# Gates' sigmoid written to PSUM, squares and copies of the embedding stage reordered, a norm sum moved

## Chip, cores, metric

One core of one Trainium2 chip. The metric is the device time of one execution in microseconds, the median of several runs. Engines are TensorE (PE), VectorE (DVE), ScalarE (ACT), GpSimd (POOL) and SyncE (SP, which only issues DMAs).

## What is computed

A two-layer hybrid encoder step in float32 over 544 tokens (512 of a prompt, 32 sampled), width 1024. Of each layer, cut to what matters here:

```python
x = x + concat([o_a, o_b, o_c, o_d]) @ w_out          # o_* from rmsnorm(x) @ w_in
x = x + square(relu(rmsnorm(x, norm_mlp) @ mlp_w1)) @ mlp_w2
x = x + (pl @ ple_w_proj) * sigmoid(rmsnorm(x, norm_ple) @ ple_w_gate)
# after both layers: y = rmsnorm(x, norm_final)
def rmsnorm(x, g): return x * rsqrt(mean(x * x) + 1e-6) * g
```

`pl` is a per-layer input of width 256. The change touches the end of the MLP, the last of the three lines, and the start of the next layer's input projection.

## The kernel before

x stays in SBUF, transposed: 8 tiles of 128 channels by 544 tokens. A matmul takes 128x128 weights and 272 tokens, so a product writes two PSUM banks. For precision every operand is split into a high part and a rest, and each product is three matmuls (high x high, high x rest, rest x high). Weights come in units of 128x1024 by DMA into a few raw buffers (SP, `load_unit`); ACT copies the high part (`high`, L904), POOL subtracts for the rest (`rest`, L782; `pair_rest`, L794), and the rest's completion (`lo_done`) is what PE waits for. Of the activations, ACT writes x times the norm's gain as high part (`norm_high`, L973) and DVE the rest (`norm_split`, L1263). The norm's sum of squares runs beside it: ACT squares a tile of x (`square_x`, L979) into one of two buffers, POOL adds it to a running sum (`add_square`, L811 and L814), PE sums over channels with a matrix of ones (`sum_x`, L1738), and ACT forms the inverse root by a logarithm and an exponential (`inv_rms`, L984). `square_x(m)` waits until sum m - 2 is done, as it writes into the buffer of square m - 2. As the products are linear, the inverse root is multiplied in only when a product leaves PSUM.

Each engine runs its own instructions in the order written, with semaphores between them. That order is written out by hand for every engine in loops over the same steps.

The MLP has 4 groups. The second half of a group is 4 pairs (p = 0 to 3) of 7 products each (A11, S1, S2, S4, S3, A12, A22), a fast matrix scheme with sums of weights and activations. Products go round through the 4 banks of `psum_t`; each waits until the product four before it was added to x by DVE (L1607 to L1619). In the last group the tiles of x become final pair by pair, so that norm copies, squares, sums and splits for the embedding norm (phase 2) are spread over the pairs. `norms` (L1574) says behind which product DVE splits which tile.

The embedding stage has 8 output tiles m: four embedding products (ple 0 to 3, two of the 8 channel tiles deep), gates 0 to 3, ple 4 to 7, gates 4 to 7, all through the two slots of `psum_p`. ACT copies a ple product to `ple_out` (`copy_ple`, L932); the product two later waits for that copy. A gate product is multiplied by rms (DVE L1720), goes through the sigmoid in place (ACT L1224, tile `rope_in` or `squares` by turns), is multiplied by its ple tile (DVE L1712) and added to x (L1713). Between these ACT copies weights for gates to come and for the next layer, and makes squares (phase 3) and next-layer norm copies; DVE splits the tile before.

Layer two begins with units one and two of the input projection (`first_units`, L1773): 7 of 8 channel tiles of each, then the last of both, which waits for the last tile of x. Then `sum_x` of the norm. ACT at that point copies the weight of unit three (which needs unit one finished), then makes the inverse root; DVE can take unit one out of PSUM only then (L1280), and PE can begin unit three only after that.

Of the kernel before, what the change touches and what calls it, by code (L numbers as in the profile page):

```python
# [20 lines left out]
ALU = mybir.AluOpType  # L21
# [310 lines left out]
def build(nc, w_units, w_kv, params, consts, x_t, p_t, conv_state, ckv_cache, kpe_cache, k_cache, v_cache,  # L332
          s_state, sconv_state, y_t, gdn_s_p, gdn_s_s, conv_p, conv_s, swa_k_p, swa_k_s, swa_v_p, swa_v_s,
          ckv_p, ckv_s, kpe_p, kpe_s, sconv_p, sconv_s):
    with ExitStack() as ctx:
# [256 lines left out]
        def slot(l, o):  # L592

            return o % 2 if o < N_PRE else 0 if o < N_IN else (o - U_OUT) % 2

        def out_of(l, o):


            if o == U_OUT + 1:
                return pt[:, 2:4, 0:HALF]  # L600
            b = slot(l, o)
            return pp[:, 2 * b:2 * b + 2, 0:HALF]
# [166 lines left out]
        def _(pool):  # L769
# [72 lines left out]
            for l in range(DEPTH):  # L842
# [19 lines left out]
                for g in range(GROUPS):  # L862
                    rest_of(l, due(g, 0, 2 * KT))
                    for p in range(PAIRS):

                        ahead = 1 if p == PAIRS - 1 else 4
                        rest_of(l, due(g, 2 * KT + 7 * p, ahead))
                        if g == GROUPS - 1 and p:
                            add_square(l, 2, 2 * p - 2)
                            if p < PAIRS - 1:  # L870
                                add_square(l, 2, 2 * p - 1)
                        rest_of(l, due(g, 2 * KT + 7 * p + ahead, 7 - ahead))
                add_square(l, 2, KT - 3)
                add_square(l, 2, KT - 2)
                add_square(l, 2, KT - 1)
                u = U_PLE + SPLIT
# [16 lines left out]
        def _(act):  # L893
# [199 lines left out]
            for l in range(DEPTH):  # L1093
# [76 lines left out]
                for g in range(GROUPS):  # L1170
# [20 lines left out]
                    for p in range(PAIRS):  # L1191
                        for k in range(7):
# [6 lines left out]
                            if g == GROUPS - 1 and p and k == 2:  # L1199
                                for m in (2 * p - 2, 2 * p - 1):  # L1200
                                    norm_high(l, 2, m)
                                    square_x(l, 2, m)
                copy_ple(l, 0)
                copy_ple(l, 1)
                norm_high(l, 2, KT - 2)
                square_x(l, 2, KT - 2)
                copy_ple(l, 2)
                norm_high(l, 2, KT - 1)
                square_x(l, 2, KT - 1)
                copy_ple(l, 3)  # L1210
                for m in range(KT):
# [7 lines left out]
                    elif l + 1 < DEPTH:  # L1219
                        if u == UNITS:  # L1220
                            act.wait_ge(*gains_in.at(l + 1, 16))
                        high(l + 1, u - UNITS)
                    act.wait_ge(*gate_in.at(l, m + 1))
                    mark(act.activation([xr, sqt][m % 2][:], [xr, sqt][m % 2][:], ACT.Sigmoid), gated)  # L1224
                    if m == 3:
                        copy_ple(l, 4)
                        copy_ple(l, 5)
                    if m < KT - 1:
                        square_x(l, 3, m)
                        if l + 1 < DEPTH:  # L1230
                            if m == 0:
                                act.wait_ge(*gains_in.at(l + 1, 16))
                            norm_high(l + 1, 0, m)
                    if m == 3:
                        copy_ple(l, 6)
                        copy_ple(l, 7)

# [9 lines left out]
        def _(dve):  # L1247
# [325 lines left out]

            norms = {(1, K_S4): 0, (2, K_S2): 1, (2, K_S4): 2, (3, K_S2): 3, (3, K_S4): 4, (3, K_S3): 5}  # L1574

# [80 lines left out]
            for l in range(DEPTH):  # L1656
# [47 lines left out]
                def add_gated(m):  # L1704
# [6 lines left out]
                    dve.wait_ge(*ple_copied.at(l, m + 1))  # L1711
                    step(dve.tensor_tensor(gate, gate, pout[:, m % 5, :], ALU.mult), l)  # L1712
                    link(dve, dve.tensor_tensor(x[:, m, :], x[:, m, :], gate, ALU.add), x_new, l)  # L1713
# [17 lines left out]
        def _(pe):  # L1731
# [26 lines left out]
            def first_units(l):  # L1758
# [5 lines left out]
                for i, (u, k) in enumerate(order):  # L1764
                    b, s = slot(l, u), place_of(u)
                    if k == 0:
                        pe.wait_ge(*lo_done.at(l, u + 1))
                        pe.wait_ge(*freed.at(l, u - 1))
# [245 lines left out]
            for l in range(DEPTH):  # L2014
                first_units(l)
                sum_x(l, 0)
                assert U_CKV > 1 and U_V0 > 1
# [268 lines left out]
```

## Time and profile before

| | us |
|---|---|
| median of 3 runs | 1600.24 (1598.3 to 1601.95) |
| the profiled execution | 1600.98, span 1599.2 |
| PE busy | 1517.0 (95%) |
| DVE, ACT, POOL busy | 1041.9, 678.2, 832.2 |
| mean granted PE clock | 0.993 of full speed |

The span runs from the first to the last instruction; every time in the views counts from its start. A timeline lists the instructions of one engine in order, neighbours of one kind merged, with idle time before them and what released them. Matmuls are pipelined, so that a merged row can last a little beyond the start of the next one.

### The profile page before, as it was taken

How to read it: one execution, taken by the hardware profiler on the slowest of the kernel's cores; microseconds unless marked ns; L12 is line 12 of the kernel's file. 1: busy time of each engine (PE TensorE's matmuls, PEld its weight loads, DVE VectorE, ACT ScalarE, POOL GpSimd, SP SyncE). 2: the span in 40 equal slices, each digit the busy share in tenths (PEclk: the TensorE clock that was granted, in tenths of full speed). 3: DMA queues.
4: the chain of work that ended last, by engine and by line, in shares of the span. 5: the costliest groups of instructions: out<-in, count | busy, mean ns of one | idle time of the engine just before them, and what ended most of it. 6: DMA issues, size and time to landing. Idle time of an engine off the chain costs nothing.

```text
span 1599.2 us, 33873 instructions
## 1 busy us (share of the span) xinstructions
PE 1517.0 (95%) x14198; PEld 1433.4 (90%) x14198; DVE 1041.9 (65%) x1738; ACT 678.2 (42%) x1202; POOL 832.2 (52%) x467
## 2 busy tenths in 40 slices
PE   6999999899999999999999999998999999999996
PEld 6889787789999999998998897877999999999895
DVE  6865557646848658586777645665478494756954
ACT  6521333344534344455455224342454443434552
POOL 3344111166775949577533440112669577584963
PEclk9999999999999999999999999999999999999998
DMA  5211011143141422322322110103332324141121
GB/s 199 80 41 42 19 37 41 46 120 107 53 146 40 146 67 87 99 67 95 98 80 67 41 29 28 41 28 71 121 99 88 105 68 140 49 140 54 53 93 69
DMA packets 43960, 123.81 MB, mean 77 GB/s; under 512 B 10976, under 2 KB 13792, under 8 KB 43552
## 3 DMA queue, kind: packets, MB, share of 16 engines
q1 hardware_dynamic: 43664, 119.86, 24.4%
q8 instruction: 113, 1.85, 0.5%
q10 hardware_dynamic: 144, 1.78, 0.3%
q14 instruction: 39, 0.32, 0.1%
HBM read 117.86 MB, written 3.76 MB: 76 GB/s over the span
## 4 chain that ended last, share of the span: by engine, by line
PE 72%; DVE 18%; ACT 5%; issue 3%; DMA 1%; POOL 1%; SPq 0%; POOLq 0%; DVEq 0%; ACTq 0%
PE psum_p L1753 35%; PE psum_t L1794 17%; PE psum_p L1808 5%; PE psum_t L1844 5%; DVE conv_out L1299 2%; PE psum_p L1773 1%; PE psum_p L1987 1%; PE psum_p L1967 1%; PE psum_t L1960 1%; PE psum_t L1955 1%; ACT w_high L904 1%; DVE probs L1513 1%; DVE squares L1712 1%; DVE w_sums L1559 1%; DVE mla_q L1330 1%
## 5 line engine op out<-in xcount | busy, mean ns | idle before, releaser
L1753 PE MATMUL psum_p<-hidden,w_high 128*128 128x272 f32 x3776 | 635.4, 290 | 11.6 <-DVE misc L1280 4.7
L1753 PEld LDWEIGHTS psum_p<-hidden,w_high 128*128 128x128 f32 x3776 | 534.7, 188 | 15.9 <-POOL w_rest L782 8.0
L782 POOL TENSOR_TENSOR w_rest<-raw,w_high 128x1024 fp32r<-128x1024 f32 x114 | 281.5, 2473 | 457.8 <-ACT w_high L904 457.8
L1753 PE MATMUL psum_p<-hidden,w_rest 128*128 128x272 f32 x1888 | 390.2, 288 | 0.0
L1753 PEld LDWEIGHTS psum_p<-hidden,w_rest 128*128 128x128 f32 x1888 | 295.9, 188 | 0.0
L794 POOL TENSOR_TENSOR w_rest<-w_sums,w_high 128x512 fp32r<-128x512 f32 x128 | 207.8, 1649 | 93.4 <-DVE w_sums L1555 55.4
L904 ACT ACTIVATE w_high<-raw 128x1024 fp32r<-128x1024 f32 x114 | 120.1, 1055 | 183.3 <-PE psum_p L1753 107.2
L1794 PE MATMUL psum_t<-hidden_split_a,w_high 128*128 128x272 f32 x896 | 177.7, 289 | 11.4 <-issue 7.8
L1794 PE MATMUL psum_t<-hidden_split_b,w_high 128*128 128x272 f32 x896 | 177.0, 288 | 0.4 <-DVE hidden_split_b L1571 0.4
L1794 PEld LDWEIGHTS psum_t<-hidden_split_a,w_high 128*128 128x128 f32 x896 | 140.1, 188 | 14.4 <-issue 14.4
L1794 PEld LDWEIGHTS psum_t<-hidden_split_b,w_high 128*128 128x128 f32 x896 | 140.2, 188 | 0.8 <-DVE hidden_split_b L1571 0.8
L1794 PE MATMUL psum_t<-hidden_split_b,w_rest 128*128 128x272 f32 x448 | 129.0, 288 | 0.0
L1794 PE MATMUL psum_t<-hidden_split_a,w_rest 128*128 128x272 f32 x448 | 128.8, 287 | 0.0
L918 ACT ACTIVATE w_high<-w_sums 128x512 fp32r<-128x512 f32 x128 | 79.6, 628 | 114.6 <-DVE w_sums L1553 58.9
L1581 DVE SCALAR_TENSOR_TENSOR rope_in<-psum_p,rms 128x544 f32<-128x544 f32 x64 | 46.3, 723 | 114.5 <-PE psum_p L1753 102.4
L782 POOL TENSOR_TENSOR w_rest<-raw_more,w_high 128x1024 fp32r<-128x1024 f32 x32 | 80.4, 2521 | 54.5 <-ACT w_high L904 54.5
L949 ACT ACTIVATE hidden_parts<-rope_in 128x544 f32<-128x544 f32 x64 | 42.2, 659 | 128.3 <-DVE rope_in L1581 128.3
L1263 DVE SCALAR_TENSOR_TENSOR hidden<-x,parameters,hidden 128x544 fp32r<-128x544 f32 x48 | 75.0, 1565 | 32.8 <-ACT hidden L973 32.2
L1808 PE MATMUL psum_p<-hidden,w_high 128*128 128x272 f32 x512 | 91.1, 300 | 0.1
L794 POOL TENSOR_TENSOR w_rest<-raw,w_high 128x512 fp32r<-128x512 f32 x48 | 75.1, 1570 | 29.0 <-ACT w_high L918 29.0
L1794 PEld LDWEIGHTS psum_t<-hidden_split_a,w_rest 128*128 128x128 f32 x448 | 84.3, 188 | 0.0
L1794 PEld LDWEIGHTS psum_t<-hidden_split_b,w_rest 128*128 128x128 f32 x448 | 84.3, 188 | 0.0
(289 smaller groups left out, 2574.8 us busy)
## 6 DMA issues: line engine op xcount, KB each, us to landing
raw<-w_units SPq DMA_DIRECT2D x146, 512.0 KB, 3.6
raw_more<-w_units SPq DMA_DIRECT2D x64, 512.0 KB, 3.6
x<-x_t SPq DMA_DIRECT2D x8, 272.0 KB, 6.4
y_t<-y SPq DMA_DIRECT2D x8, 272.0 KB, 2.1
constants<-consts ACTq DMA_DIRECT2D x1, 1737.5 KB, 8.1
ple_in<-p_t SPq DMA_DIRECT2D x2, 544.0 KB, 10.7
constants<-consts SPq DMA_DIRECT2D x1, 1088.0 KB, 5.3
w_kv<-w_kv SPq DMA_DIRECT2D x2, 256.0 KB, 5.2
```

The source lines that it names most:

```text
L782: mark(pool.tensor_tensor(wlo_at(l, s, 2), raw_at(l, u), whi_at(l, s, 2).bitcast(F32), ALU.subtract), lo_done)
L794: mark(pool.tensor_tensor(wlo_at(l, s, 1), src, whi_at(l, s, 1).bitcast(F32), ALU.subtract), lo_done)
L904: mark(act.activation(whi_at(l, place_of(u), 2), raw_at(l, u), ACT.Copy), hi_done)
L918: mark(act.activation(whi_at(l, s, 1), src, ACT.Copy), hi_done)
L949: link(act, act.activation(dst, two(xr[:]), ACT.Square), h_sq, l)
L1263: mark(dve.scalar_tensor_tensor(ha[l][:, m, 1, :], x[:, m, :], g, f(ha[l][:, m, 0, :]), ALU.mult, ALU.subtract), normed)
L1299: step(dve.scalar_tensor_tensor(dst, src[:, j:j + cols], w, dst, ALU.mult, ALU.add), l)
L1581: link(dve, dve.scalar_tensor_tensor(two(xr[:]), psum_of(l, o), 0.0, two(rms[:]), ALU.max, ALU.mult), freed, l)
L1753: ins = pe.matmul(pp[:, 2 * b + h, 0:HALF], w(l, s, 2)[:, cols(k)], rhs[:, k, part, h * HALF:(h + 1) * HALF], start=(n == 0 and z == 0), s ...
L1794: ins = pe.matmul(bank, w(l, s, 1)[:, j * P:(j + 1) * P], hs(l, j)[:, half, part, :], start=(j == 0 and z == 0), stop=(j == PAIRS - 1 and ...
L1808: ins = pe.matmul(pp[:, h, 0:HALF], w(l, s, 2)[:, k * P:(k + 1) * P], ha[l][:, k, half, h * HALF:(h + 1) * HALF], start=(k == 0 and z == 0 ...
L1844: ins = pe.matmul(dst[r, j * C:(j + 1) * C], lhsT(r), rhs(r), start=True, stop=True)
```

## The change

1. ACT writes the gate's sigmoid to two banks of `psum_t` (`sigm`); DVE multiplies that, in place of an SBUF tile, with the ple tile and writes the SBUF tile as before.
2. ACT: in the last group, squares 4 and 5 move from pair 3 to behind the pairs; squares 6 and 7 behind all four ple copies. At gate 3, ple copy 4 comes ahead of the wait for the gate, 5, 6 and 7 right behind the sigmoid.
3. POOL: in the last group, sums 2 and 3 move from pair 2 to pair 3, sum 4 from pair 3 to behind the pairs.
4. DVE: in the last group, split 1 moves from behind S2 of pair 2 to behind S4, split 2 from behind S4 to behind A22.
5. PE: in layer two, the norm's sum moves from behind units one and two to ahead of the seventh channel tile of unit two.

No instruction is added or removed.

```diff
--- before.py
+++ after.py
@@ -593,6 +593,8 @@
 
             return o % 2 if o < N_PRE else 0 if o < N_IN else (o - U_OUT) % 2
 
+        sigm = pt[:, 2:4, 0:HALF]
+
         def out_of(l, o):
 
 
@@ -865,14 +867,12 @@
 
                         ahead = 1 if p == PAIRS - 1 else 4
                         rest_of(l, due(g, 2 * KT + 7 * p, ahead))
-                        if g == GROUPS - 1 and p:
-                            add_square(l, 2, 2 * p - 2)
-                            if p < PAIRS - 1:
-                                add_square(l, 2, 2 * p - 1)
+                        if g == GROUPS - 1 and p != 2:
+                            for m in ((), (0, 1), (), (2, 3))[p]:
+                                add_square(l, 2, m)
                         rest_of(l, due(g, 2 * KT + 7 * p + ahead, 7 - ahead))
-                add_square(l, 2, KT - 3)
-                add_square(l, 2, KT - 2)
-                add_square(l, 2, KT - 1)
+                for m in range(4, KT):
+                    add_square(l, 2, m)
                 u = U_PLE + SPLIT
                 for m in range(KT - 1):
 
@@ -1197,17 +1197,21 @@
                             if k == 0:
                                 copy_first(l, g, p)
                             if g == GROUPS - 1 and p and k == 2:
-                                for m in (2 * p - 2, 2 * p - 1):
-                                    norm_high(l, 2, m)
-                                    square_x(l, 2, m)
+                                norm_high(l, 2, 2 * p - 2)
+                                norm_high(l, 2, 2 * p - 1)
+                                if p < PAIRS - 1:
+                                    square_x(l, 2, 2 * p - 2)
+                                    square_x(l, 2, 2 * p - 1)
+                square_x(l, 2, KT - 4)
+                square_x(l, 2, KT - 3)
                 copy_ple(l, 0)
                 copy_ple(l, 1)
                 norm_high(l, 2, KT - 2)
-                square_x(l, 2, KT - 2)
                 copy_ple(l, 2)
                 norm_high(l, 2, KT - 1)
+                copy_ple(l, 3)
+                square_x(l, 2, KT - 2)
                 square_x(l, 2, KT - 1)
-                copy_ple(l, 3)
                 for m in range(KT):
                     if m % 4 == 0:
                         high(l, U_PLE + SPLIT + 5 * (m // 4))
@@ -1220,20 +1224,20 @@
                         if u == UNITS:
                             act.wait_ge(*gains_in.at(l + 1, 16))
                         high(l + 1, u - UNITS)
-                    act.wait_ge(*gate_in.at(l, m + 1))
-                    mark(act.activation([xr, sqt][m % 2][:], [xr, sqt][m % 2][:], ACT.Sigmoid), gated)
                     if m == 3:
                         copy_ple(l, 4)
+                    act.wait_ge(*gate_in.at(l, m + 1))
+                    mark(act.activation(sigm, two([xr, sqt][m % 2][:]), ACT.Sigmoid), gated)
+                    if m == 3:
                         copy_ple(l, 5)
+                        copy_ple(l, 6)
+                        copy_ple(l, 7)
                     if m < KT - 1:
                         square_x(l, 3, m)
                         if l + 1 < DEPTH:
                             if m == 0:
                                 act.wait_ge(*gains_in.at(l + 1, 16))
                             norm_high(l + 1, 0, m)
-                    if m == 3:
-                        copy_ple(l, 6)
-                        copy_ple(l, 7)
 
             act.preload_act_table_set(nat)
             square_x(DEPTH, 0, KT - 1)
@@ -1571,7 +1575,7 @@
                 mark(dve.tensor_tensor(hs(l, j)[:, 1, a:b, :], hq[:, a:b, :], f(hs(l, j)[:, 0, a:b, :]), ALU.subtract),
                      hidden)
 
-            norms = {(1, K_S4): 0, (2, K_S2): 1, (2, K_S4): 2, (3, K_S2): 3, (3, K_S4): 4, (3, K_S3): 5}
+            norms = {(1, K_S4): 0, (2, K_S4): 1, (2, K_A22): 2, (3, K_S2): 3, (3, K_S4): 4, (3, K_S3): 5}
 
             def mlp_group(l, g):
                 for i in range(KT):
@@ -1709,7 +1713,7 @@
                         norm_split(l + 1, 0, m - 1)
                     dve.wait_ge(*gated.at(l, m + 1))
                     dve.wait_ge(*ple_copied.at(l, m + 1))
-                    step(dve.tensor_tensor(gate, gate, pout[:, m % 5, :], ALU.mult), l)
+                    step(dve.tensor_tensor(two(gate), sigm, two(pout[:, m % 5, :]), ALU.mult), l)
                     link(dve, dve.tensor_tensor(x[:, m, :], x[:, m, :], gate, ALU.add), x_new, l)
 
                 for m in range(KT):
@@ -1763,6 +1767,8 @@
                     order = [(u, k) for i in range(KT + 2) for u, k in ((0, i), (1, i - 2)) if 0 <= k < KT]
                 for i, (u, k) in enumerate(order):
                     b, s = slot(l, u), place_of(u)
+                    if l and (u, k) == (1, KT - 2):
+                        sum_x(l, 0)
                     if k == 0:
                         pe.wait_ge(*lo_done.at(l, u + 1))
                         pe.wait_ge(*freed.at(l, u - 1))
@@ -2013,7 +2019,8 @@
 
             for l in range(DEPTH):
                 first_units(l)
-                sum_x(l, 0)
+                if l == 0:
+                    sum_x(l, 0)
                 assert U_CKV > 1 and U_V0 > 1
                 for u in range(2, N_PRE):
                     for item, *a in HOOKS[2 * u - 2]:
```

## Rows read from the trace of the kernel before

**Rows 1.** The page, part 1: engine, busy us, share, instructions.
```profile
PE 1517.0 (95%) x14198; PEld 1433.4 (90%) x14198; DVE 1041.9 (65%) x1738; ACT 678.2 (42%) x1202; POOL 832.2 (52%) x467
```

**Rows 2.** Timeline of PE: start, us, line, tiles, count [idle before, releaser].
```profile
721.80 0.49 PE L1794 MATMUL psum_t<-hidden_split_a,w_high 128*128 128x272 f32 x2 [1.60 <-DVE x L1619]
...
734.90 0.74 PE L1753 MATMUL psum_p<-ple_split,w_high 128*128 128x272 f32 x4 [1.77 <-issue]
...
746.97 1.08 PE L1738 MATMUL psum_t<-x_squares_summed,constants 128*128 128x272 f32 x4
...
753.91 0.67 PE L1753 MATMUL psum_p<-hidden,w_high 128*128 128x272 f32 x4
...
766.24 0.77 PE L1753 MATMUL psum_p<-ple_split,w_high 128*128 128x272 f32 x4
...
771.01 0.74 PE L1753 MATMUL psum_p<-ple_split,w_high 128*128 128x272 f32 x4 [0.85 <-ACT ple_out L932]
...
775.80 0.74 PE L1753 MATMUL psum_p<-hidden,w_high 128*128 128x272 f32 x4 [1.56 <-ACT ple_out L932]
...
812.04 1.08 PE L1738 MATMUL psum_t<-x_squares_summed,constants 128*128 128x272 f32 x4
...
815.46 0.79 PE L1753 MATMUL psum_p<-hidden,w_high 128*128 128x272 f32 x2 [2.34 <-DVE misc L1280]
...
1557.56 0.74 PE L1753 MATMUL psum_p<-hidden,w_high 128*128 128x272 f32 x4 [0.68 <-ACT ple_out L932]
```

**Rows 3.** Timeline of DVE, last two pairs of layer one.
```profile
718.35 1.22 DVE L1612 TENSOR_TENSOR x<-x,pair_parts 128x544 f32<-128x544 f32 x1
...
719.61 1.69 DVE L1263 SCALAR_TENSOR_TENSOR hidden<-x,parameters,hidden 128x544 fp32r<-128x544 f32 x1
...
721.23 0.43 DVE L1619 TENSOR_TENSOR x<-psum_t,x 128x272 f32<-128x272 f32 x1
...
723.40 1.34 DVE L1615 TENSOR_TENSOR x<-x,pair_parts 128x544 f32<-128x544 f32 x1
...
739.52 3.66 DVE L1263 SCALAR_TENSOR_TENSOR hidden<-x,parameters,hidden 128x544 fp32r<-128x544 f32 x2 [1.50 <-ACT hidden L973]
```

**Rows 4.** Timeline of POOL (GpSimd), pairs and embedding stage of layer one.
```profile
728.35 3.65 POOL L814 TENSOR_TENSOR x_squares_summed<-x_squares_summed,x_squared 128x544 f32<-128x544 f32 x2
...
731.97 2.83 POOL L782 TENSOR_TENSOR w_rest<-raw,w_high 128x1024 fp32r<-128x1024 f32 x1
...
751.32 2.40 POOL L782 TENSOR_TENSOR w_rest<-raw,w_high 128x1024 fp32r<-128x1024 f32 x1 [4.57 <-ACT w_high L904]
...
763.51 2.68 POOL L782 TENSOR_TENSOR w_rest<-raw,w_high 128x1024 fp32r<-128x1024 f32 x1 [0.16 <-ACT w_high L904]
```

**Rows 5.** Timeline of ACT, embedding stage and units one to three.
```profile
750.18 1.06 ACT L904 ACTIVATE w_high<-raw 128x1024 fp32r<-128x1024 f32 x1 [0.69 <-DMA raw<-w_units]
...
770.26 1.11 ACT L932 ACTIVATE ple_out<-psum_p 128x544 f32<-128x544 f32 x2
...
811.57 1.06 ACT L904 ACTIVATE w_high<-raw 128x1024 fp32r<-128x1024 f32 x1 [2.67 <-PE psum_p L1773]
...
813.16 0.71 ACT L984 ACTIVATE rms<-psum_t,constants 128x544 f32<-128x544 f32 x1 [0.53 <-PE psum_t L1738]
```

**Rows 6.** The chain that ended last, after layer one's norm splits: start, us, what.
```profile
744.06 6.10 DMA raw<-w_units
```

**Rows 7.** Line 1224, the sigmoids: duration in ns, smallest/median/largest.
```profile
L1224 ACT ACTIVATE rope_in<-rope_in x8: 640/642/660, 752.6 to 1576.9; 128x544 f32<-128x544 f32 x8
```

**Rows 8.** Timeline of DVE, gates two, three of layer one, six of layer two.
```profile
764.01 2.76 DVE L1712 TENSOR_TENSOR rope_in<-rope_in,ple_out 128x544 f32<-128x544 f32 x1
...
766.81 0.73 DVE L1713 TENSOR_TENSOR x<-x,rope_in 128x544 f32<-128x544 f32 x1
...
770.39 2.67 DVE L1712 TENSOR_TENSOR squares<-squares,ple_out 128x544 f32<-128x544 f32 x1 [0.15 <-ACT squares L1224]
...
1577.56 0.73 DVE L1712 TENSOR_TENSOR rope_in<-rope_in,ple_out 128x544 f32<-128x544 f32 x1 [0.72 <-ACT rope_in L1224]
```

## The prediction

> **What bounds the kernel now.** The page's first part comes first: TensorE (PE) is busy for 1517.0 of 1599.2 us, so time can only come out of PE's gaps or its own work [rows 1]. The change adds and removes no matmul; it can only act on gaps. Next I read the waits of PE, and then PE's timeline around the places the diff touches: the last MLP group's pairs, the embedding stage (four products of the embedding, "ple", four gates, four ple, four gates) and the first units of layer two. Both layers show one pattern, so I work on layer one's stage (715 to 816 us) and carry it to layer two's (1500 to 1582 us). A normal pair or ple product takes 1.5 us of PE, a gate product 6.03. PE's gaps [rows 2]:
> - 1.60 before pair 3's first product (721.80), small slips on the next two, and 1.77 before the first ple product (734.90).
> - Gate 3 ends at about 766.2 (the second block's first ple product starts at 766.24), four ple products should take 6.0, yet gate 4 starts only at 775.80. That is 9.56 for 6.0: 3.6 lost, of which the two rows with ple_out name 0.85 and 1.56. In layer two the same place loses only about 0.8, just before 1557.56 (its row names 0.68).
> - 2.34 before 815.46, after the norm sum, which is PE's last work before layer two's third unit.
>
> **Pairs: the norm splits move.** The releaser of 721.80 is VectorE's (DVE) addition at 721.23 (S4 of pair 2); it stood behind a norm split of 1.69 [rows 3]. With the split moved behind it, the addition starts when the 1.22 one ends, at 719.6, is done at 720.05, and the product starts at 720.15: 1.65 earlier. But the split (1.3 to 1.7) now stands before S3's addition and half a pair sum, for which the next product waits: that addition ends at about 722.2 in place of 723.4, and the product starts 1.1 to 1.4 earlier. I take 1.2, bounds 1.0 and 1.65.
>
> **GpSimd: sums two and three leave the way.** The weight rest of the ple products (731.97, 2.83) stood behind two square sums, 3.65 together; PE's 734.90 follows its end at 734.80 [rows 4]. Without the sums it starts at 728.35 (ACT copies its high part right after pair 3's first product's, near 725) and ends by 731.2; pair 3, 1.2 earlier, ends at 731.9. So the whole 1.77 goes and the cover is 0.7.
>
> **What that turns into.** The deferred sums are queued behind this weight, and ScalarE (ACT) now has squares 4 and 5 after the pairs and ahead of ple copies 0 and 1. Square 5 waits for sum 3; sums cost 1.3 to 1.85 each, so sum 3 ends at 733.9 to 734.9 and copy 0 at 735.2 to 736.1. The third ple product, which needs copy 0, could start at 731.9 + 3.0 = 734.9: 0.3 to 1.2 lost. Copy 2 still stands behind norm copy 6, which waits for DVE's last additions (about 737.3 to 738). Gate 0 so starts at 738.7 to 739.4 against 740.95. Of 1.2 + 1.77 = 2.97, I keep **1.9** (bounds 1.0 and 2.97). The next norm sum, at gate 0's end (746.97 before), needs the eight square sums; they end near 744.2, PE is there at 745.1: covered by 0.9.
>
> **A DMA that doesn't move as far.** Gate 2 (753.91) uses a weight whose raw load is issued behind the next layer's parameters, and these wait for the last norm split (739.52 and 3.66 for the two) [rows 3]. From there: load 744.06 + 6.10, high copy 750.18, rest 751.32 to 753.72, PE 753.91 [rows 2, 4, 5, 6]. DVE's two splits wait for ACT's norm copies, which move by about 1 us only, as DVE's own queue there is full. So gate 2 starts at about 752.7 where PE would be there at 752.0: 0.7 given back (0 to 0.9). Layer two loads no next layer; its load has nothing in front, so I charge nothing.
>
> **The gate's multiply.** The sigmoid takes 0.64 to 0.66 us from SBUF to SBUF [rows 7]. No row shows ACT writing PSUM; the nearest are the same engine's reads of it, two ple copies of this size in 1.11 [rows 5]. I take 0.65, no gain or loss. The multiply beside GpSimd's weight rest (763.51 to 766.19) took 2.76, ending 0.6 after it; with GpSimd idle, 0.73 [rows 4, 8]. With its gate in PSUM I take 0.73. But the addition to x behind it (0.73 at 766.81) reads two SBUF tensors, as the multiply did, and now meets the same GpSimd instruction: it ends 0.6 after that one's end. The multiply's 2 us become a gain of only 0.75 per gate in when x is ready. ACT and DVE need 6.3 to 6.4 per gate in layer one (the next multiply starts 6.4 after 764.01, at 770.39) [rows 8]; the chain falls to 5.6, under PE's 6.03. That clears gate 3's lateness.
>
> The Trainium skill (SBUF — State Buffer, section SBUF: two separate sides) says a VectorE instruction with two SBUF inputs and a GpSimd one exclude each other for a whole instruction. By that rule the addition inherits the wait, as I work it out; without it each gate would gain 2 us, and the sum would not change, since PE then sets the pace.
>
> **The second ple block.** Copies 4 and 5 came after sigmoid 3 (770.26, 1.11 for both), 6 and 7 after square 3 and a norm copy, whence the gap before 775.80 [rows 2, 5]. Now copy 4 comes before the wait for gate 3, 5 to 7 right after the sigmoid. ACT is free at gate 3 plus 1.9 (high copy included), ple 4 is done at plus 1.6, so copies 4, 5, 6 end at plus 2.4, 3.7, 5.2, and the products need them at plus 3.1, 4.6, 6.1. The loss of 3.6 goes to 0.0 to 0.5; I take a gain of **3.5**. Squares and norm copy 3 are later by up to three copies (1.7); the next one waiting is gate 5's weight, ready 0.6 before PE then. In layer two 0.8 goes.
>
> **The sum inside unit two.** Before: PE ends unit one and two, runs the sum (812.04), ACT copies unit three's weight (811.57 to 812.63, freed by unit one's end), idles 0.53, and takes the logarithm at 813.16; PE is released at 815.46 [rows 2, 5]. Now the sum stands before the last three steps. The sum's 0.75 to 0.95 delays unit one's end, and with it ACT's copy, which comes ahead of the logarithm: that starts at 811.57 + 0.9 + 1.06 = 813.5, against 813.16. So the part costs **0.4** (bounds: 0.5 gained, 0.9 lost). PE's added wait inside unit two is for x's last sum. That is ready about 6.4 us after unit one begins and is needed at plus 9.8: covered.
>
> **Sum.** Layer one: −1.9 + 0.7 − 3.5 + 0.4 = −4.3. Layer two: −1.9 − 0.8 = −2.7. The tail after the last gate has GpSimd idle and its multiply is 0.73 already, so nothing there. Together −7.0. The profiled execution took 1600.98 us (span 1599.2, 1.8 around it) and gives 1594.0; the median of the runs is 0.7 lower, so **1593.2 us**.
>
> **Rivals.**
> - **All gaps close.** Sums 2 and 3 run at 1.3 and copy 0 is in time: layer one −2.97 − 3.6, layer two −2.97 − 0.8, sum part 0: −10.3, 1589.9. For it: only two of GpSimd's instructions are in the way. Against: DVE and GpSimd are both full there.
> - **The stall moves to the copies.** Copy 0 waits for square 5 for as long as GpSimd waited before, and gate 0 gains at most 0.2 in each layer: −0.2 − 3.5 + 0.4 and −0.2 − 0.8, −4.3, 1595.9. For it: the diff leaves square 5 ahead of copy 0.
> - **The multiply stays slow.** GpSimd holds DVE up with one operand in PSUM too: the chain remains at 6.3 and gate 3's own lateness of 1.3 stays: −5.7, 1594.5.
> - **Slower: ACT's write to PSUM is dear.** Each sigmoid stands between two DVE instructions, 16 in all. Slack is 0.45 per gate; the rest of the gain is 7.0/16 = 0.44. From a sigmoid of about 1.55 us the kernel loses; were it 2.5, as the multiply now at its slowest, 16 x (1.85 − 0.9) = 15 more: 1615. Against: about 0.56 for a read of PSUM.
>
> The Trainium skill (ScalarE: Activation LUTs, section Step-by-step) calls PSUM the lower-latency destination for an activation. By that the last rival falls; no row of this trace shows it.
>
> **How the numbers follow.** My forecast has 0.60, all gaps close 0.12, stall at the copies 0.16, slow multiply 0.06, dear write 0.03, and 0.03 for other slips to no change. The range runs from all gaps closed to beyond the stall at the copies, with 1 us for the spread of medians: 1589.5 to 1596.8. A measurement can tell 0.2% (3.2 us) from no change. The forecast and the first three rivals are faster by more, though a quarter of the second falls short: faster 0.90, same 0.06, slower 0.04.
>
> **What the profile after would show.** Multiply groups near 0.73 us in place of 2.6 and additions to x near 2.0 in place of 0.73; no PE gap before the first ple product and none at ple 6 and gate 4; a new one before the third ple, released by ple_out; a DMA or GpSimd release before gate 2 in layer one only; the wait before unit three at 2.3 to 2.8. A sigmoid over 0.8, or a gap at pair 3 as long as before, would make me wrong.

## The result: 5 us faster, and the profile after

| | before | after |
|---|---|---|
| median | 1602.96 us (1598.3 to 1606.03, 20 runs) | 1597.24 us (1592.53 to 1604.27, 20 runs) |
| profiled execution, span | 1600.98, 1599.2 | 1595.09, 1593.3 |
| mean granted PE clock of it | 0.993 | 0.991 |

The ratio is 0.9967, 95% interval 0.9958 to 0.9975: the kernel is faster by 5.3 us (4.0 to 6.7 of 1603). The forecast was 7.0 us less than 1600.24, a ratio of 0.9956. The direction holds; the gain is smaller, and the absolute time lies 0.4 us above the range. Of the 4.0 us between 1593.2 and 1597.24, 2.7 are the starting point, as the kernel before has over 20 runs a median 2.7 us above that of its first three; 1.3 are missing gain (5.7 between the medians in place of 7.0).

Single runs of one kernel range over up to 12 us here, so the study goes by the lengths of stages inside a trace. The anchor of each layer is DVE's first S1 addition of pair 2 in the last group (716.10 us before, 715.53 after in layer one; 1500.81 and 1496.43 in layer two). Stages that an edit doesn't touch repeat to 0.1 us from kernel to kernel, but for one late DMA (below). Starts on PE, in us from the anchor ("ple 4" and "gate 4" open the second block's products; "end" is unit three in layer one, the final norm sum in layer two):

| | ple 0 | gate 0 | gate 1 | ple 4 | gate 4 | end |
|---|---|---|---|---|---|---|
| layer one before | 18.80 | 24.85 | 31.59 | 50.14 | 59.70 | 99.36 |
| layer one after | 15.78 | 23.76 | 31.14 | 49.33 | 55.30 | 95.45 |
| change | −3.02 | −1.09 | −0.45 | −0.81 | −4.40 | **−3.91** |
| layer two before | 18.84 | 24.90 | 31.64 | 49.92 | 56.75 | 86.40 |
| layer two after | 15.79 | 23.78 | 31.18 | 49.37 | 55.35 | 84.90 |
| change | −3.05 | −1.12 | −0.46 | −0.55 | −1.40 | **−1.50** |

Together −5.41 of the 5.89 between the two profiled executions. The rest is a difference of 0.57 ahead of layer one's anchor, where the diff changes no instruction, less 0.1 between the stages; I leave it as scatter.

The page after, part 1, against [rows 1]: PE's work is the same, DVE has 19 us less.

```profile
PE 1517.9 (95%) x14198; PEld 1434.4 (90%) x14198; DVE 1022.7 (64%) x1738; ACT 679.3 (43%) x1202; POOL 833.5 (52%) x467
```

PE's timeline after. The first three rows are the gaps of layer one's embedding stage, then come gate 4 and unit three, then two gaps of layer two; compare [rows 2].

```profile
731.31 0.74 PE L1757 MATMUL psum_p<-ple_split,w_high 128*128 128x272 f32 x4 [0.42 <-issue]
...
736.22 0.73 PE L1757 MATMUL psum_p<-ple_split,w_high 128*128 128x272 f32 x4 [1.68 <-ACT ple_out L932]
...
746.67 0.77 PE L1757 MATMUL psum_p<-hidden,w_high 128*128 128x272 f32 x4 [0.28 <-POOL w_rest L784]
...
770.83 0.67 PE L1757 MATMUL psum_p<-hidden,w_high 128*128 128x272 f32 x4
...
810.98 1.27 PE L1757 MATMUL psum_p<-hidden,w_high 128*128 128x272 f32 x4 [2.91 <-POOL w_rest L784]
...
1517.14 0.74 PE L1757 MATMUL psum_p<-ple_split,w_high 128*128 128x272 f32 x4 [1.69 <-ACT ple_out L932]
...
1527.61 0.77 PE L1757 MATMUL psum_p<-hidden,w_high 128*128 128x272 f32 x4 [0.31 <-POOL w_rest L784]
```

The 1.60 ahead of pair 3 is gone (no row names a wait there), the 1.77 ahead of the first embedding product is 0.42 (GpSimd's rest of its weight ends at 731.21), and the second block and gate 4 (770.83) have no gap. In their place stand 1.68 ahead of the third product and a short wait on POOL ahead of gate 1. That short wait is where the missing part of the gain is, as POOL's timeline after shows, against [rows 4]:

```profile
726.62 1.77 POOL L796 TENSOR_TENSOR w_rest<-raw,w_high 128x512 fp32r<-128x512 f32 x1
728.35 2.86 POOL L784 TENSOR_TENSOR w_rest<-raw,w_high 128x1024 fp32r<-128x1024 f32 x1
731.16 3.65 POOL L816 TENSOR_TENSOR x_squares_summed<-x_squares_summed,x_squared 128x544 f32<-128x544 f32 x2
734.78 2.87 POOL L784 TENSOR_TENSOR w_rest<-raw,w_high 128x1024 fp32r<-128x1024 f32 x1
737.61 6.68 POOL L816 TENSOR_TENSOR x_squares_summed<-x_squares_summed,x_squared 128x544 f32<-128x544 f32 x4
744.25 2.37 POOL L784 TENSOR_TENSOR w_rest<-raw,w_high 128x1024 fp32r<-128x1024 f32 x1
```

After the first row, a weight of pair 3, come five without one idle stretch: the weight for the embedding products, sums 2 and 3, gate 0's weight, sums 4 to 7, gate 1's weight. The change put the first of them ahead of two sums, but the total of the five is what it was (18.3 against 18.4 us), and they end at 746.62; gate 1 starts at 746.67. Before, that queue ended at 746.76 and PE reached gate 1 at 747.69, 0.93 later. PE came 1.1 earlier to gate 0 and met the end of the queue.

The queue does not even begin earlier. It starts at 728.35 in both traces, although the anchor is 0.57 earlier in the one after: 12.82 us from the anchor in place of 12.25. Most of that is the first row, 1.77 where the same instruction took 1.30 before. It starts while a pair addition of DVE is running, which reads two SBUF tensors and in the trace before came behind it:

```profile
725.43 1.81 DVE L1616 TENSOR_TENSOR x<-x,pair_parts 128x544 f32<-128x544 f32 x1
```

All eight kernels here with the norm splits moved begin the queue at 12.80 to 12.83, all six without at 12.24 to 12.31. With the splits moved alone it is 12.81. So the edit that brings PE forward makes GpSimd 0.5 us later.

### The profile page after: what moved, and what is told of

Same layout as the page of the kernel before. It is cut to its first block, busy times and chain, and to the rows that moved or that the text cites. A ratio compares the mean times of both kernels' runs of the same rounds, so it can differ in the third digit from the quotient of the medians.

```text
span 1593.3 us, 33875 instructions
## 1 busy us (share of the span) xinstructions
PE 1517.9 (95%) x14198; PEld 1434.4 (90%) x14198; DVE 1022.7 (64%) x1738; ACT 679.3 (43%) x1202; POOL 833.5 (52%) x467
## 3 DMA queue, kind: packets, MB, share of 16 engines
q10 hardware_dynamic: 144, 1.78, 0.3%
## 4 chain that ended last, share of the span: by engine, by line
PE 73%; DVE 13%; POOL 6%; issue 4%; ACT 3%; DMA 0%; SPq 0%; POOLq 0%; DVEq 0%; ACTq 0%
PE psum_p L1757 37%; PE psum_t L1800 15%; PE psum_p L1814 6%; PE psum_t L1850 5%; POOL w_rest L796 4%; DVE conv_out L1303 2%; PE psum_p L1993 1%; POOL x_squares_summed L816 1%; PE psum_p L1779 1%; PE psum_p L1973 1%; POOL w_rest L784 1%; PE psum_t L1966 1%; PE psum_t L1961 1%; DVE probs L1517 1%; DVE mla_q L1334 1%
## 5 line engine op out<-in xcount | busy, mean ns | idle before, releaser
L1267 DVE SCALAR_TENSOR_TENSOR hidden<-x,parameters,hidden 128x544 fp32r<-128x544 f32 x48 | 68.3, 1422 | 33.8 <-ACT hidden L973 33.1
```

Of the source, the lines that this page charges most:

```text
L1267: mark(dve.scalar_tensor_tensor(ha[l][:, m, 1, :], x[:, m, :], g, f(ha[l][:, m, 0, :]), ALU.mult, ALU.subtract), normed)
```

## Experiments

Where a run is called by one part, it is the kernel before with that part alone. Each is one execution, except the best version and the one step more, with five each; the lengths of stages carry the comparison. The expectations of the sigmoids alone and of the sum put back name pair 2, but their lengths (111.4, 107.5, 106.9, 98.5, 96.9) count from the addition of pair 1, 12.0 us before the anchor used in the results.

**The second block: sigmoids in PSUM alone.**

```diff
+        sigm = pt[:, 2:4, 0:HALF]
...
-mark(act.activation([xr, sqt][m % 2][:], [xr, sqt][m % 2][:], ACT.Sigmoid), gated)
+mark(act.activation(sigm, two([xr, sqt][m % 2][:]), ACT.Sigmoid), gated)
...
-step(dve.tensor_tensor(gate, gate, pout[:, m % 5, :], ALU.mult), l)
+step(dve.tensor_tensor(two(gate), sigm, two(pout[:, m % 5, :]), ALU.mult), l)
```

> The kernel before with the sigmoid in PSUM alone. Lengths are counted from DVE's S1 addition of pair 2 to PE's first product of unit three of layer two (111.4 us before, 107.5 after) and, in layer two, from the same addition to PE's last norm sum (98.5 before, 96.9 after). Theory (the multiply no longer waits for GpSimd, the addition behind it inherits the wait, the chain per gate falls from 6.3 to 5.6, under PE's 6.03): multiplies 0.73, additions near 2.0; gate 3 is not late, so copies 4 to 7 come about 2.5 earlier: layer one 2.7 shorter, layer two 0.8 shorter. Rival (GpSimd holds DVE up with one operand in PSUM too): multiplies stay at 2.5 to 2.7, both layers unchanged.

Measured: layer one ends at 98.12 (−1.24), layer two at 85.43 (−0.97); the block from ple 4 to gate 4 takes 7.29 in place of 9.56. All 16 multiplies take 0.72 and the additions behind them up to 2.04 (median 1.76), so the rival falls. The 2.7 expected for layer one did not come: the block gave 2.3, and 1.0 of it is lost on the way, as gate 2's load landed later in this run. It was issued as long after the anchor as before (28.0 us) but took 7.42 in place of 6.10, and ACT waits for it:

```profile
755.93 1.06 ACT L906 ACTIVATE w_high<-raw 128x1024 fp32r<-128x1024 f32 x1 [1.98 <-DMA raw<-w_units]
```

**The copies around gate 3 alone.**

```diff
+                    if m == 3:
+                        copy_ple(l, 4)
                     act.wait_ge(*gate_in.at(l, m + 1))
                     mark(act.activation(...), gated)
                     if m == 3:
-                        copy_ple(l, 4)
                         copy_ple(l, 5)
+                        copy_ple(l, 6)
+                        copy_ple(l, 7)
...
-                    if m == 3:
-                        copy_ple(l, 6)
-                        copy_ple(l, 7)
```

> The kernel before with ple copy 4 ahead of the wait for gate 3 and 5 to 7 behind its sigmoid, nothing else. Theory (gate 4 waited for copy 6, which stood behind square 3): gate 4 starts 2.0 to 2.5 us earlier in layer one, the lateness of gate 3 remains; 0.8 in layer two. So each of this and the sigmoid alone gives most of the 3.6 of the second ple block, and together no more than that. Rival (the two parts add up): 0.9 here, and the rest comes only with the sigmoid.

Measured: 97.01 (−2.35) and 85.45 (−0.95), the block 7.28.

**Both.**

> The kernel before with the sigmoids in PSUM and the copies around gate 3 reordered, nothing else. Alone each took 2.3 us from the second embedding block (9.56 to 7.29 and 7.28), and in layer two each took about 0.95. Theory: they overlap, since four products need 6.0: gate 4 starts 6.0 to 6.1 after the fourth embedding product; layer one ends at 95.8 if gate 2's load is not later than before and at 96.9 if it is (1.0, as with the sigmoids alone), layer two at 85.3 to 85.5. Rival: they add, as two waits on separate engines: layer two at 84.5, and a block shorter than the 6.0 of its products, which can't be.

Measured: the block takes 5.99, layer one ends at 95.74 (−3.62), layer two at 85.45 (−0.95). So the two take the same gain in layer two, and in layer one the sum is capped by the products' own 6.0, as expected. This pair of edits is nearly all of layer one's gain.

**The norm sum, both ways: moved alone, and the changed kernel with the sum put back behind unit two.**

```diff
+                    if l and (u, k) == (1, KT - 2):
+                        sum_x(l, 0)
...
-                sum_x(l, 0)
+                if l == 0:
+                    sum_x(l, 0)
```

> The kernel before with layer two's norm sum inside unit two alone. Theory (the sum delays unit one's end, behind which ACT's high copy and GpSimd's rest of unit three's weight stand): layer one's length grows by 0.4 to 0.6, layer two's is unchanged, and unit three is released by GpSimd's weight rest in place of DVE. Rival (the earlier sum makes the inverse root earlier): 0.5 shorter.

> The kernel after with layer two's norm sum back behind units one and two. Theory: layer one's length falls from 107.5 to 106.9, layer two's stays at 96.9. Rival (the move pays off once the gates are faster): it grows.

Measured: alone, layer one ends at 99.93, 0.57 later; with the move taken out of the changed kernel, at 94.89, 0.56 earlier. The edit costs 0.57 us wherever it stands. What releases unit three is another thing with it than without, as the two restarts of PE show (the sum alone, then the changed kernel with the sum put back):

```profile
818.34 0.77 PE L1753 MATMUL psum_p<-hidden,w_high 128*128 128x272 f32 x4 [2.90 <-POOL w_rest L782]
```

```profile
815.75 0.74 PE L1757 MATMUL psum_p<-hidden,w_high 128*128 128x272 f32 x4 [2.34 <-DVE misc L1284]
```

The sum delays unit one's end by its own 0.7, with it ACT's copy of unit three's weight, and POOL's rest of that weight becomes the last to arrive.

**The norm splits alone.**

```diff
-norms = {(1, K_S4): 0, (2, K_S2): 1, (2, K_S4): 2, ...}
+norms = {(1, K_S4): 0, (2, K_S4): 1, (2, K_A22): 2, ...}
```

> The kernel before with the two norm splits moved alone. In the kernel after, GpSimd has no idle time from the pairs to the weight rest for gate 1, which ends at 746.62 (746.76 before), and PE starts gate 1 at 746.67. Theory (GpSimd's queue sets the start of gate 1): the 1.60 gap at pair 3 closes by 1.2 or more, and the first ple product then waits longer for its weight rest by the same; gate 1 moves by less than 0.3 in either layer. Rival (the terms of my sum add up): both layers 1.2 shorter.

Measured: PE comes to the first embedding weight 1.7 earlier, as the theory had it, but gate 1 starts 3.2 later, layer one ends at 102.09 and layer two at 89.04: 2.73 and 2.64 us **longer**. Neither the theory nor the rival had that. PE's restart in that kernel, and its granted clock by stretches (us; busy PE, PEld, DVE, ACT, POOL; clock, DMA share, GB/s):

```profile
737.89 1.24 PE L1753 MATMUL psum_p<-ple_split,w_high 128*128 128x272 f32 x4 [3.98 <-issue]
738.93 0.66 PE L1753 MATMUL psum_p<-ple_split,w_rest 128*128 128x272 f32 x2
```

```profile
730.00:740.00 10.00, 6.02 (x41) 5.83 (x40) 9.03 (x9) 2.90 (x4) 9.86 (x6) 0.85 0.27 77
740.00:748.00 8.00, 8.00 (x52) 8.00 (x51) 1.76 (x2) 4.92 (x9) 5.42 (x4) 0.75 0.09 37
748.00:756.00 8.00, 8.00 (x63) 7.84 (x62) 0.72 (x1) 2.66 (x4) 3.24 (x2) 1.00 0.78 276
```

POOL (9.86 of 10 us busy) delivers the first embedding weight no earlier, at 19.2 from the anchor against 18.7, so PE's wait there grows from 1.77 to 3.98, and the first product is 0.5 later. Behind the wait the products run at half clock (0.50 granted from 738 to 743): six matmuls, four and two, take 1.36 us in place of 0.75 until about 743.5, and gate 0 is 3.2 later. In layer one the longer wait costs 0.5, the clock behind it 2.7; in layer two the same gap of 3.98 costs 0.5 and 2.2.

**The sums, squares and first copies alone (without the splits).**

```diff
-                        if g == GROUPS - 1 and p:
-                            add_square(l, 2, 2 * p - 2)
-                            if p < PAIRS - 1:
-                                add_square(l, 2, 2 * p - 1)
+                        if g == GROUPS - 1 and p != 2:
+                            for m in ((), (0, 1), (), (2, 3))[p]:
+                                add_square(l, 2, m)
...
```

> The kernel before with square sums two and three moved behind the last pair's weight, squares 4 to 7 and copies 0 to 3 in the changed order, and nothing else: the norm splits stay where they were. By the prediction's step for GpSimd the wait of 1.77 before the first embedding product goes by itself: that product starts 17.0 after the anchor in place of 18.80, gate 0 about 0.6 to 1.2 earlier than before (24.85), and gate 1 at 31.1, set by GpSimd's queue, 0.5 earlier than before, so layer one is 98.9 and layer two 85.9. Rival: the two edits need each other; without the norm splits moved the first embedding product gains under 0.5, or the wait grows and TensorE's clock falls after it as in the run with the norm splits alone, and each layer is no shorter or 2 to 3 us longer.

Measured: ple 0 at 16.89 (−1.91), gate 0 at 23.94 (−0.91), gate 1 at 31.15 (−0.44), layer one ends at 98.29 (−1.07), layer two at 85.59 (−0.81). So this part works alone, where the splits alone harm. Layer one gained 0.6 more than expected, layer two 0.3. Against the whole change (15.78, 23.76, 31.14) the splits add 1.11 at ple 0, 0.18 at gate 0 and 0.01 at gate 1: POOL's rest of gate 1's weight ends at 31.10 here and at 31.09 in the changed kernel, and it hides everything gained ahead of it. The two ends are equal by different ways: here the queue begins 0.5 earlier from the anchor, and sums 4 to 7 take 7.2 in place of 6.7. In POOL's timeline of this kernel that row is:

```profile
744.61 2.38 POOL L782 TENSOR_TENSOR w_rest<-raw,w_high 128x1024 fp32r<-128x1024 f32 x1
```

The parts nearly add up, for layer one −3.62 − 1.07 + 0.57 = −4.12 against −3.91 for the whole, for layer two −0.95 − 0.81 = −1.76 against −1.50. The difference is counted twice: 0.26 and 0.23 of this part's gain lie in the second block (9.30 and 6.60 in place of 9.56 and 6.83), which the sigmoids and copies bring to 6.0 anyway. That leaves nothing at either end for the splits; the changed kernel without them was not run.

**What holds gate 1: two sums off POOL.** The changed kernel, with sums 6 and 7 made by DVE, which is idle then.

```diff
-                for m in range(4, KT):
+                for m in range(4, KT - 2):
                     add_square(l, 2, m)
...
                     norm_split(l, 2, KT - 1)
+                    for m in (KT - 2, KT - 1):
+                        dve.wait_ge(*squared.at(l, square_no(2, m)))
+                        dve.wait_ge(*summed.at(l, square_no(2, m) - 1))
+                        dve.tensor_tensor(sumx[:], sumx[:], sqx[:, m % 2, :], ALU.add).then_inc(summed.sem, 1)
```

> The kernel after, with square sums 6 and 7 of the embedding norm added by DVE behind its last norm split, in place of GpSimd. Theory (GpSimd's queue sets gate 1's start): its rest for gate 1 ends 2 to 3 us before PE needs it; gate 1 follows the norm sum by 0.75 in place of 1.36, so both layers are about 0.6 shorter, and no more, since gate 0 still waits for the ple copies. Rival (gate 1 waits for the DMA or ACT's high copy of that weight): unchanged.

Measured: gate 0 unchanged (23.77), gate 1 at 30.51 in place of 31.14, the layers end at 94.91 (−0.54) and 84.32 (−0.58), and gate 1 waits for nothing. POOL's queue was the bound. What the theory had wrong is the margin: the rest ends 0.6 ahead of gate 1, not 2 to 3, as it now waits 1.78 for ACT's high copy.

**What holds the third product: copies 0 and 1 ahead of squares 4 and 5, in the changed kernel.**

```diff
-                square_x(l, 2, KT - 4)
-                square_x(l, 2, KT - 3)
                 copy_ple(l, 0)
+                square_x(l, 2, KT - 4)
                 copy_ple(l, 1)
+                square_x(l, 2, KT - 3)
```

> The kernel after, with ple copy 0 ahead of square 4 and copy 1 ahead of square 5. Theory: the third ple product starts 1.5 to 1.9 earlier, gate 0 1.0 to 1.9 earlier, but gate 1 not by more than 0.2, because GpSimd's rest for it still ends at 746.6. Rival (square 5 ahead of copy 0 is the whole of the missing microsecond): gate 1 moves too, both layers 1.0 to 1.5 shorter.

Measured: the gap of 1.68 goes and gate 0 starts at 22.20 (−1.56), but gate 1 at 31.10 and the ends at 95.41 and 84.82: 0.04 and 0.08 gained. PE, at gates 0 and 1, hits POOL's queue instead:

```profile
739.98 0.77 PE L1757 MATMUL psum_p<-hidden,w_high 128*128 128x272 f32 x4 [0.20 <-POOL w_rest L784]
...
746.67 1.16 PE L1742 MATMUL psum_t<-x_squares_summed,constants 128*128 128x272 f32 x4 [0.40 <-POOL x_squares_summed L816]
...
748.88 0.77 PE L1757 MATMUL psum_p<-hidden,w_high 128*128 128x272 f32 x4 [1.05 <-POOL w_rest L784]
```

**Both of these.**

> The kernel after with both edits: sums 6 and 7 by DVE, copies 0 and 1 ahead of squares 4 and 5. Theory (two limits in a row, copies for gate 0, GpSimd for gate 1): both layers 1.5 to 2.2 shorter than after, more than the sum of the two edits alone (0.6 and 0). Rival (they add up): 0.6.

Measured: gate 0 at 22.19, gate 1 at 29.93, ends at 94.24 and 83.67: −1.21 and −1.23, twice what the two give singly (0.58 and 0.66), but under the 1.5 to 2.2 expected. With POOL lighter, the early copies count; gate 1 then waits 0.53 for a rest that itself waited 1.78 for ACT's high copy.

**The best of it: both of these, and the norm sum put back behind unit two.**

> The changed kernel with three more edits: square sums 6 and 7 of the embedding stage on VectorE, embedding copies 0 and 1 each ahead of squares 4 and 5, and the norm sum back behind unit two. If GpSimd's queue to gate 1's weight and the late copy 0 are what the change left in the stage, the three add: layer one (from the anchor to unit three) 95.45 - 1.21 - 0.56 = 93.7 us, layer two 84.90 - 1.23 = 83.7, together 3.0 us less than the changed kernel and 8.4 less than the kernel before, a ratio near 0.9945 to it. If what is saved ahead of the units is only waited for behind them, layer one stays at 94.2 or above and the ratio is 0.995 to 0.997, as for the changed kernel.

Measured: layer one 93.68, layer two 83.68; median 1594.45 us (1593.15 to 1596.82, 5 runs), ratio to the kernel before 0.9951, interval 0.9938 to 0.9964. By the stages it is 3.0 us shorter than the changed kernel (95.45 + 84.90 less 93.68 + 83.68) and 8.4 shorter than the kernel before. The two ratios overlap at the edges of their intervals, so it is by the stages that it beats the change. Its POOL timeline shows what is left:

```profile
740.10 3.64 POOL L816 TENSOR_TENSOR x_squares_summed<-x_squares_summed,x_squared 128x544 f32<-128x544 f32 x2
745.52 2.36 POOL L784 TENSOR_TENSOR w_rest<-raw,w_high 128x1024 fp32r<-128x1024 f32 x1 [1.78 <-ACT w_high L904]
```

**One step more: ACT's high copy of gate 1's weight ahead of square 7.**

```diff
                 square_x(l, 2, KT - 2)
+                high(l, U_PLE + SPLIT)
                 square_x(l, 2, KT - 1)
                 for m in range(KT):
                     if m % 4 == 0:
-                        high(l, U_PLE + SPLIT + 5 * (m // 4))
+                        if m:
+                            high(l, U_PLE + SPLIT + 5 * (m // 4))
```

> As the version with all three edits, and ScalarE makes the high part of gate 1's weight ahead of square 7 in place of behind it. Theory: in the version with the sums on VectorE and the copies first, gate 1 waited 0.53 for GpSimd's rest of that weight, which waited 1.78 for the high copy, which stood behind square 7 and so behind a square sum (1.14); with the copy ahead the gap goes and each layer is 0.4 to 0.5 shorter: layer one 93.2, layer two 83.2. Rival: square 7, its sum and so the norm sum are each about 1.0 later, TensorE meets the norm sum before it is ready and waits there instead: no gain, or up to 0.5 lost, in each layer. As a second rival the weight's place is not yet free at that time and the copy waits there, with square 7 behind it: a loss of more than 0.5.

Measured: worse, 94.31 and 84.27 (+0.63, +0.59); ratio to the kernel before 0.9959 (0.9946 to 0.9973). The first rival holds in kind, a little beyond its 0.5: the norm sum comes first on PE and now waits for the last square sum, 1.17 in place of a gap of 0.52. The high copy itself starts without a wait, so the second rival falls.

```profile
746.10 1.15 PE L1748 MATMUL psum_t<-x_squares_summed,constants 128*128 128x272 f32 x4 [1.17 <-DVE x_squares_summed L1635]
```

## Why the prediction was off

**Pairs and the first embedding product: right in the sum, by luck in its parts.** 1.2 + 1.77 = 2.97 was forecast; ple 0 came 3.02 earlier in layer one and 3.05 in layer two. But PE reached the first embedding product 1.67 earlier, not 1.2 (the upper bound was 1.65), and the wait there did not go: 0.42 of 1.77 is left. The two misses cancel. I had taken GpSimd's time from 728.35 on as unmoved by the splits, and it is 0.57 later from the anchor. Without the splits the wait does go, and ple 0 gains 1.91. What I didn't see either is that the splits depend on the other half; alone their part is a loss.

**"Of 1.2 + 1.77 = 2.97, I keep 1.9": wrong; 0.45 was kept.** This step failed, in both layers, and it is the whole miss of layer two. It failed twice. First, the new wait for copy 0. I gave it 0.3 to 1.2; gate 0 follows ple 0 by 7.98 in place of 6.05, so 1.9 was lost, and gate 0 gained 1.1. The rows after are ACT's:

```profile
734.91 0.66 ACT L979 ACTIVATE x_squared<-x 128x544 f32<-128x544 f32 x1 [1.13 <-POOL x_squares_summed L816]
735.47 1.12 ACT L932 ACTIVATE ple_out<-psum_p 128x544 f32<-128x544 f32 x2
```

The order is as forecast: sum 3 (ends at 734.8), square 5, copy 0 (ends near 736.1), the product at 736.22. These are the latest times that I gave, 734.9 and 736.1, but I had them on the clock of the trace before, and from the anchor they are 0.5 later than that: GpSimd's late start again. Second, and worse, I followed POOL's moved sums to the norm sum only ("they end near 744.2, PE is there at 745.1: covered by 0.9"). The sums did end at 744.29. But behind them in the queue stands gate 1's weight rest, 2.4 us, so 744.2 + 2.4 = 746.6, while PE would have been ready for gate 1 near 745.8. It ended at 746.62. The forecast had both numbers and didn't add them. Added, they would have made the gain at gate 1 about 1.0 (747.69 less 746.65), the lower bound; it is less because the queue's end comes 0.43 later from the anchor. The kept gain is thus the slack that the queue's end left before, 0.93, less this 0.43 and the hand-over, whatever is won ahead of it; the runs with the sums on DVE and with the copies first show it from both sides.

**The DMA ahead of gate 2, 0.7 given back: not there.** Its premise was that DVE's last two norm splits move by about 1 us only. They do not take 3.66 together from 739.52 any more [rows 3]:

```profile
737.33 0.90 DVE L1267 SCALAR_TENSOR_TENSOR hidden<-x,parameters,hidden 128x544 fp32r<-128x544 f32 x1 [1.11 <-ACT hidden L973]
739.29 0.78 DVE L1267 SCALAR_TENSOR_TENSOR hidden<-x,parameters,hidden 128x544 fp32r<-128x544 f32 x1 [1.06 <-ACT hidden L973]
```

They end at 740.07, 3.1 earlier: ACT's second norm copy comes at 738.51 against 740.37, as square 6 no longer stands ahead of it and pair 3 is earlier, and neither split is stretched as both were before. The traces show an order: before, GpSimd's sum starts at 739.42 and the split 0.1 behind it takes 1.84; after, the split starts at 737.33, ahead of the sum at 737.61, and takes 0.90 while the sum takes 1.84 (the last two sums, with no split beside them, take 1.36 and 1.35). The one that starts second is the one that is stretched. ACT copies gate 2's weight with no DMA wait. From gate 1 to ple 4 layer one even gains 0.36, so this term was −0.36 in place of +0.7, which hides most of the first miss there. That a late landing can cost time is shown by the run with the sigmoids alone (1.0), but there the transfer was slow, not late in its issue.

**The multiply and the addition: right.** DVE around gate 2 after, against [rows 8]:

```profile
760.70 0.72 DVE L1716 TENSOR_TENSOR rope_in<-psum_t,ple_out 128x544 f32<-128x544 f32 x1
761.46 2.03 DVE L1717 TENSOR_TENSOR x<-x,rope_in 128x544 f32<-128x544 f32 x1
```

All 16 multiplies take 0.72 to 0.73 (median before 2.6), and the addition to x that follows has the wait, median 1.75 in place of 0.73. The addition above ends at 763.49, 0.6 after GpSimd's rest beside it, as forecast. By the lock rule of the Trainium skill (SBUF — State Buffer, section SBUF: two separate sides) a VectorE instruction with two SBUF inputs and a GpSimd one that reads SBUF block each other for a whole instruction. The trace agrees, with 0.72 for the multiply, one of whose inputs is in PSUM, and 2.03 for the addition. The sigmoid into PSUM takes 0.60 to 0.63 against 0.64 to 0.66 [rows 7], so the dear write is ruled out. This agrees with the Trainium skill (ScalarE: Activation LUTs, section Step-by-step), which calls PSUM the lower-latency destination.

**The second block: right.** 3.5 forecast for layer one, 3.59 measured (9.56 to 5.97); 0.8 for layer two, 0.85 measured. The share of each edit was not in my working: either alone gives 2.3 in layer one, and in layer two either alone gives all.

**The sum inside unit two: right in sign, small in size.** +0.4 forecast, +0.57 measured, and by another last link: POOL's rest of unit three's weight, where I had ACT's logarithm. PE's wait there is 2.91, a little over the 2.3 to 2.8 that I gave.

Layer one by these steps: −0.45 − 0.36 − 3.59 + 0.49 (gate 4 to the end) = −3.91 for a forecast of −1.9 + 0.7 − 3.5 + 0.4 = −4.3. Layer two: −0.46 − 0.09 − 0.85 − 0.10 = −1.50 for −1.9 − 0.8 = −2.7. The sum of −5.41 lies nearer to the rival of the stall at the copies (−4.3, 0.2 kept per layer) than to the forecast's −7.0, with the queue as a second cause that the rival didn't name. The range's upper end stood on it, but it was put on a median of three runs, 2.7 us below what 20 runs give.

## What to carry to other kernels

When an edit reorders an engine's queue, add up the whole queue to its last item that another engine waits for, not only to the item that moved: reordering brings the first delivery forward and leaves the last where it was, and the slack at that last one (here 0.93 us) caps the gain. Judge edits at one stall together: two that each took 2.3 us took 3.6 and no more, while one that gave 0.04 alone gave 0.67 once another had made room for it. And carry a time from the old trace over only from an anchor in the stage, and ask which instruction of DVE will now start ahead of which of GpSimd: here one that did made GpSimd 0.5 us later.

## What the runs showed of the hardware

A gap on TensorE can cost more than its length: behind 3.98 us of idle the engine was granted half its clock, 1.2 in place of 2.4 GHz, and the stage grew by 2.7 us, though the edit had removed a wait. The restart of unit three can be of the same kind; the stages in the tables end there, so this cost stands outside them. In the changed kernel, behind 2.91 of idle, the clock by stretches is:

```profile
811.00:815.00 4.00, 4.00 (x20) 4.00 (x21) 3.89 (x6) 3.94 (x5) 2.26 (x1) 0.58 0.56 156
815.00:822.00 7.00, 7.00 (x65) 6.85 (x63) 6.06 (x12) 4.36 (x7) 1.99 (x1) 1.00 0.16 63
```

The products there take 1.11 and 0.65 in place of 0.67 and 0.41 until about 814.4. Not every such gap is followed by it. The changed kernel with the sum put back has 2.34 of idle and restarts at full speed (815.75, above), but about 1 us later the clock falls to half as well, until 820.2; the best version has the same 2.34 and stays at full clock:

```profile
817.77 1.11 PE L1757 MATMUL psum_p<-hidden,w_high 128*128 128x272 f32 x4
```

```profile
811.67 0.74 PE L1761 MATMUL psum_p<-hidden,w_high 128*128 128x272 f32 x4 [2.34 <-DVE misc L1284]
812.25 0.41 PE L1761 MATMUL psum_p<-hidden,w_rest 128*128 128x272 f32 x2
812.50 0.67 PE L1761 MATMUL psum_p<-hidden,w_high 128*128 128x272 f32 x4
```

Of the 14 traces, whose gap here is 2.34 or 2.90 to 2.91, eight fall to half clock between 0.2 us ahead of the restart and 1.4 behind it, and six do not, with both lengths of gap on both sides. What decides was not tried.

The order in which DVE and GpSimd start decides which of them is stretched, as said above for the norm splits (0.90 or 1.84) and for the weight ahead of the queue (1.30 or 1.77); no run varied that order by itself.

Over the 20 runs of the changed kernel the time falls as the mean granted clock rises (0.985 to 0.993, correlation −0.87, about 1.2 us for each 0.001), so most of the scatter of single runs goes with the clock; this is why stages, and not single times, carry the experiments.
